# Expert weights of a mixture-of-experts stage in ten 1 MB buffers: four gate and up pairs and two down buffers in place of three sets of three

**Profiler page.** The page is one execution under the profiler, slowest core; times in us unless marked ns, Lnnn a source line. Parts: engine busy times, 40 slices in busy tenths (PEclk is TensorE's granted clock), DMA queues, the critical chain, the costliest instruction groups (busy, mean ns, idle before and its releaser), DMA issues.

```text
span 700.6 us, 7992 instructions
## 1 busy us (share of the span) xinstructions
PE 602.0 (86%) x3068; PEld 474.9 (68%) x3068; DVE 532.4 (76%) x670; ACT 336.1 (48%) x449; POOL 140.8 (20%) x96
## 2 busy tenths in 40 slices
PE   0889999999999979999999999934999998999540
PEld 0369778899887656556678888824788877778430
DVE  1493599999999776998963520698999887888577
ACT  5143124231113655567645311364588787787542
POOL 0002000005994000000222432012032322222300
PEclk9899999999999989999999999975999999999865
DMA  7973855555002100000344400098799999997663
GB/s 283 411 264 111 337 181 181 185 204 203 18 1 86 61 1 0 1 0 1 121 150 164 147 1 1 0 353 310 288 395 413 383 352 352 378 358 271 244 256 150
DMA packets 44188, 133.41 MB, mean 190 GB/s; under 512 B 9328, under 2 KB 18132, under 8 KB 36472
## 3 DMA queue, kind: packets, MB, share of 16 engines
q1 hardware_dynamic: 36552, 121.49, 46.1%
q0 software_dynamic: 5184, 10.50, 4.0%
q10 hardware_dynamic: 2416, 0.92, 0.5%
HBM read 126.96 MB, written 14.32 MB: 202 GB/s over the span
## 4 chain that ended last, share of the span: by engine, by line
PE 47%; DVE 31%; DMA 16%; ACT 3%; issue 2%; SPq 1%; ACTq 0%; DVEq 0%; POOL 0%; POOLq 0%
DMA m_raw<-in_moe_w_down_dram 10%; DVE cy L1502 10%; PE ps L578 8%; PE ps L580 8%; PE ps L579 8%; DMA raw<-in_w_ada_dram 4%; PE ps L889 3%; PE ps L890 2%; PE ps L891 2%; PE ps L742 2%; DVE w_lo L1460 2%; PE ps L560 2%; DVE dn L1644 1%; DVE ss_qk L1617 1%; PE ps L868 1%
## 5 line engine op out<-in xcount | busy, mean ns | idle before, releaser
L1502 DVE SCALAR_TENSOR_TENSOR cy<-cu,tapw,cy 128x655 f32<-128x655 f32 x120 | 114.7, 956 | 3.5
L1920 DVE TENSOR_TENSOR gu_lo<-m_raw,gu_hi 128x2048 fp32r<-128x2048 f32 x36 | 82.2, 2289 | 8.5 <-ACT gu_hi L1222 7.0
L1222 ACT ACTIVATE gu_hi<-m_raw 128x2048 fp32r<-128x2048 f32 x36 | 68.8, 1918 | 17.6 <-DMA m_raw<-in_moe_w_gate_dram 9.0
L1373 POOL TENSOR_TENSOR w_lo<-raw,w_hi 128x2048 fp32r<-128x2048 f32 x7 | 32.8, 4680 | 164.1 <-ACT w_hi L1151 164.1
L889 PE MATMUL ps<-gu_hi,xt_h 128*128 128x512 f32 x136 | 55.8, 410 | 7.6 <-DVE gu_lo L1920 7.6
L578 PE MATMUL ps<-w_hi,mix 128*128 128x512 f32 x140 | 54.9, 392 | 0.0
L580 PE MATMUL ps<-w_hi,mix 128*128 128x512 f32 x140 | 54.5, 390 | 0.0
L579 PE MATMUL ps<-w_lo,mix 128*128 128x512 f32 x140 | 54.5, 389 | 0.0
L890 PE MATMUL ps<-gu_lo,xt_h 128*128 128x512 f32 x136 | 54.1, 398 | 0.0
L891 PE MATMUL ps<-gu_hi,xt_l 128*128 128x512 f32 x136 | 54.1, 398 | 0.0
L618 PE MATMUL ps<-hT,w_hi 128*128 128x320 f32 x160 | 48.7, 312 | 0.0
(11 more groups left out here) (364 smaller groups left out, 1461.2 us busy)
## 6 DMA issues: line engine op xcount, KB each, us to landing
raw<-in_w_ada_dram SPq DMA_DIRECT2D x24, 1024.0 KB, 7.3
m_raw<-in_moe_w_gate_dram SPq DMA_DIRECT2D x18, 1024.0 KB, 9.7
m_raw<-in_moe_w_up_dram SPq DMA_DIRECT2D x18, 1024.0 KB, 13.0
m_raw<-in_moe_w_down_dram SPq DMA_DIRECT2D x18, 1024.0 KB, 14.8
raw<-in_w_in_dram SPq DMA_DIRECT2D x11, 1024.0 KB, 7.1
raw<-in_w_out_dram SPq DMA_DIRECT2D x8, 1024.0 KB, 5.4
h_rows<-h2k SPq DMA_DIRECT2D x5, 512.0 KB, 11.7
ya<-y_rows SPq DMA_DIRECT2D x5, 512.0 KB, 7.6
```

The source lines that it names most:

```text
L1222: act.activation(gu_hi[q][:, :, u * FF:(u + 1) * FF], m_raw[3 * s + u][:, :].rearrange("p (k n) -> p k n", k=KB), ACT.Copy).then_inc((g_hi ...
L1502: ins = dve.scalar_tensor_tensor(out=cy[:, blk, :], in0=cu[:, blk, i:i + CY], scalar=w, in1=cy[:, blk, :], op0=MUL, op1=ADD)
L1920: dve.tensor_tensor(gu_lo[s][:, u, :, :], m_raw[3 * s + u][:, :].rearrange("p (k n) -> p k n", k=KB), gu_hi[q][:, :, u * FF:(u + 1) * FF]. ...
```

**Timings so far.**

| what | us |
|---|---|
| median of three runs | 704.09 |
| the profiled execution's own time | 702.52 |
| span of the profile | 700.6 |
| TensorE busy | 602.0 (86%) |
| VectorE busy | 532.4 (76%) |
| ScalarE busy | 336.1 (48%) |
| gate, up, down chunk, issue to landing, median | 9.7, 13.0, 14.8 |
| `w_out` chunk of 1 MB, issue to landing, median | 5.4 |
| share of the chain that ended last: DMA of down weights | 10% |

**Task.**

```python
hffn = rms_norm(x, p['norm_ffn'][l]) * (1 + sc2) + sh2
x = x + g2 * hier_moe(hffn, l, p)
...
def hier_moe(h, l, p):
    ...  # top group of 4, top 2 experts inside it: gates (T, 16), two of them nonzero in a row
    hid = jax.nn.silu(jnp.einsum('td,edf->tef', x, p['moe_w_gate'][l])) * jnp.einsum('td,edf->tef', x, p['moe_w_up'][l])
    out = jnp.einsum('tef,efd->td', hid * gates[:, :, None].astype(hid.dtype), p['moe_w_down'][l])
    return out.reshape(B, L, D)
...
return rms_norm(x, p['final_norm']), ks, vs
```

**Patch.**

`m_raw` has ten buffers. Eight are four gate and up pairs, so SyncE asks for gate and up of expert i+4 once hidden i is made. Two are down buffers, so it asks for down of i+1 once the down product of i-1 is done. The tenth buffer lies where other tiles of the router stage and the last gate `g2t` lie: the down load of expert 1 waits for the logits, and `g2t` is loaded after the down product of expert 15, ahead of the loads of the loop of extra tiles. The squares of the last stage go to PSUM banks, and the last stage's loads count on the semaphores `tile_moved`.

```diff
@@ -56,7 +56,7 @@
 NTILE = NE + N_OV
 Q1 = NE // 2
 N_LIST1 = NTILE + 2 - NE + NTILE + 2
-SETS = 3
+PAIRS, DOWNS = 4, 2
 
 
 def build(nc, x_prompt, x_sample, cache_k, cache_v, c, c_ctx, w_ada, b_ada, norm_mix, norm_ffn, w_in, w_out,
...
@@ -189,11 +189,11 @@
     iota = rsmall("iota", [P])
     ovf = rsmall("ovf", [N_OV])
 
-    M_SLOT = [R1 + 8192 * n for n in range(5)] + [R2 + 8192 * n for n in range(4)]
+    M_SLOT = [R1 + 8192 * n for n in range(4)] + [R2 + 8192 * n for n in range(4)] + [R1 + 32768, L]
     m_raw = [at(f"m_raw{n}", [CHUNK], o) for n, o in enumerate(M_SLOT)]
-    gu_lo = [at(f"gu_lo{s}", [2, KB, FF], M_SLOT[3 * s], f32r) for s in range(SETS)]
-    assert all(M_SLOT[3 * s + 1] == M_SLOT[3 * s] + 8192 for s in range(SETS))
-    d_lo = [at(f"d_lo{s}", [2, D], M_SLOT[3 * s + 2], f32r) for s in range(SETS)]
+    gu_lo = [at(f"gu_lo{s}", [2, KB, FF], M_SLOT[2 * s], f32r) for s in range(PAIRS)]
+    assert all(M_SLOT[2 * s + 1] == M_SLOT[2 * s] + 8192 for s in range(PAIRS))
+    d_lo = [at(f"d_lo{s}", [2, D], M_SLOT[s], f32r) for s in (2 * PAIRS, 2 * PAIRS + 1, 4)]
     gu_hi = [at(f"gu_hi{q}", [KB, 2 * FF], R, f32r) for q, R in enumerate((RAW, HL))]
     d_hi = [at(f"d_hi{q}", [2, D], RAW + 16384 + 8192 * q, f32r) for q in range(2)]
     xt_h = [at(f"xt_h{q}", [KB, P], HL + 16384 + 8192 * q, f32r) for q in range(2)]
...
@@ -209,10 +209,9 @@
     ht_h = [at(f"ht_h{q}", [2, P], L + 30720 + 2048 * q, f32r) for q in range(2)]
     ht_l = [at(f"ht_l{q}", [2, P], L + 31744 + 2048 * q, f32r) for q in range(2)]
 
-    Y_SLOT = [M_SLOT[n] for n in (0, 1, 2, 6, 7)]
+    Y_SLOT = [M_SLOT[n] for n in (2, 3, 5, 6, 7)]
     ya = [at(f"ya{t}", [D], Y_SLOT[t]) for t in range(TT)]
     yb = [at(f"yb{t}", [D], Y_SLOT[t] + 4096) for t in range(TT)]
-    ysq = [at(f"ysq{s}", [D], M_SLOT[8] + 4096 * s) for s in range(2)]
 
     ident, ones = small("ident", [P]), small("ones", [P])
     vec, tapw = small("vec", [N_ROWS]), small("tapw", [TAPS * 4])
...
@@ -272,13 +271,12 @@
     h2_gain, h2_made, x2T_ps, x2T_made, lg_ps, wrc_step = sems("h2_gain h2_made x2T_ps x2T_made lg_ps wrc_step")
     gsub_made, gexp_made, A_made, rank_ps, gates_made, hot_made, idx_ps, idx_made, np_made, iota_in, xg_clear, destc_made = sems(
         "gsub_made gexp_made A_made rank_ps gates_made hot_made idx_ps idx_made np_made iota_in xg_clear destc_made")
-    m_in = [sem(f"m_in{n}") for n in range(3 * SETS)]
-    hid_made = [sem(f"hid_made{s}") for s in range(SETS)]
+    m_in = [sem(f"m_in{n}") for n in range(2 * PAIRS + DOWNS)]
+    hid_made = [sem(f"hid_made{s}") for s in range(PAIRS)]
     xg_in = [sem(f"xg_in{q}") for q in range(2)]
     y_sent = [sem(f"y_sent{q}") for q in range(2)]
     g_hi, u_hi, gu_split, dh_made, dl_made, xt_ps, xt_hi, xt_lo, gu_ps, sg_made, ht_ps, ht_hi, ht_lo, dn_ps, ys_made, idxc_made = sems(
         "g_hi u_hi gu_split dh_made dl_made xt_ps xt_hi xt_lo gu_ps sg_made ht_ps ht_hi ht_lo dn_ps ys_made idxc_made")
-    ya_in = [sem(f"ya_in{t}") for t in range(TT)]
     ya_scaled, x3_made, yo_made = sems("ya_scaled x3_made yo_made")
 
 
...
@@ -337,9 +335,21 @@
     def mixrow(k):
         return mix1[:, k] if k < 4 else mix2[:, k] if k < 8 else mix2[:, k - 8] if k < 12 else mix1[:, k - 8]
 
-    def raw_set(i):
-
-        return i % SETS if isinstance(i, int) else NE % SETS
+    def gu_set(i):
+
+        return i % PAIRS if isinstance(i, int) else NE % PAIRS
+
+    def gu_count(i):
+
+        return i // PAIRS + 1 if isinstance(i, int) else i - (NE - NE // PAIRS - 1)
+
+    def d_set(i):
+
+        return i % DOWNS if isinstance(i, int) else NE % DOWNS
+
+    def d_count(i):
+
+        return i // DOWNS + 1 if isinstance(i, int) else i - (NE - NE // DOWNS - 1)
 
     def hi_set(i):
 
...
@@ -351,17 +361,14 @@
 
     def down_slot(i):
 
-        return SETS - 1 if not isinstance(i, int) or i == NE else raw_set(i)
-
-    def set_count(i):
-
-        return i // SETS + 1 if isinstance(i, int) else i - (NE - NE // SETS - 1)
-
-    def load_weights(eng, e, q, m):
+        return DOWNS if not isinstance(i, int) or i == NE else d_set(i)
+
+    def load_weights(eng, e, i, m):
 
         at_e = slice(e, e + 1) if isinstance(e, int) else bass.ds(e, 1)
         src = (w_g, w_u, w_d)[m][:, at_e, :, :].rearrange("p a k n -> p (a k) n")
-        eng.dma_start(m_raw[3 * q + m][:, :].rearrange("p (k n) -> p k n", k=KB if m < 2 else 2), src).then_inc(m_in[3 * q + m], 16)
+        n = 2 * gu_set(i) + m if m < 2 else 2 * PAIRS + d_set(i)
+        eng.dma_start(m_raw[n][:, :].rearrange("p (k n) -> p k n", k=KB if m < 2 else 2), src).then_inc(m_in[n], 16)
 
     UNITS = HEADS + KV
 
...
@@ -489,44 +496,47 @@
         load_weights(sp, 1, 1, 1)
         for t in range(2, TT):
             store_rows(t)
+        sp.wait_ge(lg_ps, 3)
         load_weights(sp, 1, 1, 2)
         sp.wait_ge(xg_in[0], 16)
-        for m in range(3):
-            load_weights(sp, 2, 2, m)
-
-        for i in range(NE + 2 - SETS):
-            if i + SETS == NE:
+        for i in range(2, PAIRS):
+            load_weights(sp, i, i, 0)
+            load_weights(sp, i, i, 1)
+
+        for i in range(NE):
+            if i + PAIRS == NE:
                 sp.wait_ge(np_made, 1)
                 extra = sp.value_load(npi[0:1, 0:1], min_val=1, max_val=N_OV)
                 first_e = sp.value_load(tile_e[0:1, NE:NE + 1], min_val=0, max_val=NE - 1)
-            if i + SETS <= NE:
-                sp.wait_ge(hid_made[raw_set(i)], set_count(i))
-                load_weights(sp, i + SETS if i + SETS < NE else first_e, raw_set(i), 0)
-                load_weights(sp, i + SETS if i + SETS < NE else first_e, raw_set(i), 1)
-            if i >= 1:
+            if i + PAIRS <= NE:
+                sp.wait_ge(hid_made[gu_set(i)], gu_count(i))
+                load_weights(sp, i + PAIRS if i + PAIRS < NE else first_e, i + PAIRS, 0)
+                load_weights(sp, i + PAIRS if i + PAIRS < NE else first_e, i + PAIRS, 1)
+            if i >= 1 and i - 1 + DOWNS <= NE:
                 sp.wait_ge(dn_ps, i)
-                load_weights(sp, i - 1 + SETS if i - 1 + SETS < NE else first_e, raw_set(i - 1), 2)
+                load_weights(sp, i - 1 + DOWNS if i - 1 + DOWNS < NE else first_e, i - 1 + DOWNS, 2)
+        sp.wait_ge(dn_ps, NE)
         for cnd in range(2):
             sp.dma_start(g2t[:, cnd, :], row[cnd, 3].partition_broadcast(P)).then_inc(g1_in, 16)
 
         with sp.Fori(0, extra) as r:
             e = sp.value_load(tile_e[0:1, bass.ds(r + (NE + 1), 1)], min_val=0, max_val=NE - 1)
-            sp.wait_ge(hid_made[NE % SETS], r + (NE // SETS + 1))
-            load_weights(sp, e, NE % SETS, 0)
-            load_weights(sp, e, NE % SETS, 1)
+            sp.wait_ge(hid_made[NE % PAIRS], r + (NE // PAIRS + 1))
+            load_weights(sp, e, NE, 0)
+            load_weights(sp, e, NE, 1)
             sp.wait_ge(dl_made, r + (NE + 1))
-            load_weights(sp, e, NE % SETS, 2)
+            load_weights(sp, e, NE, 2)
         sp.wait_ge(y_sent[1], 16 * Q1)
         sp.wait_ge(y_sent[0], extra * 16 + 16 * Q1)
         for t in range(TT):
             for a, y in ((0, ya), (1, yb)):
-                sp.dma_start(y[t][:, :], y_rows[a * TOK + t * P:a * TOK + (t + 1) * P, :]).then_inc(ya_in[t], 16)
+                sp.dma_start(y[t][:, :], y_rows[a * TOK + t * P:a * TOK + (t + 1) * P, :]).then_inc(tile_moved[t], 16)
 
         for t in range(TT):
             sp.wait_ge(yo_made, t + 1)
             sp.dma_start(y_sample[0, t * P:(t + 1) * P, :] if t < LT else y_prompt[0], yb[t][:, :]).then_inc(tile_moved[t], 16)
         for t in range(TT):
-            sp.wait_ge(tile_moved[t], 48)
+            sp.wait_ge(tile_moved[t], 80)
         sp.wait_ge(rows_sent, 64)
         sp.wait_ge(out_sent, 32)
 
...
@@ -1217,15 +1227,15 @@
 
         def gate_up_hi(i, u):
 
-            q, s = hi_set(i), raw_set(i)
-            act.wait_ge(m_in[3 * s + u], 16 * set_count(i))
-            act.activation(gu_hi[q][:, :, u * FF:(u + 1) * FF], m_raw[3 * s + u][:, :].rearrange("p (k n) -> p k n", k=KB),
+            q, n = hi_set(i), 2 * gu_set(i) + u
+            act.wait_ge(m_in[n], 16 * gu_count(i))
+            act.activation(gu_hi[q][:, :, u * FF:(u + 1) * FF], m_raw[n][:, :].rearrange("p (k n) -> p k n", k=KB),
                            ACT.Copy).then_inc((g_hi, u_hi)[u], 1)
 
         def down_hi(i):
-            q, s = hi_set(i), raw_set(i)
-            act.wait_ge(m_in[3 * s + 2], 16 * set_count(i))
-            act.activation(d_hi[q][:, :, :].rearrange("p f n -> p (f n)"), m_raw[3 * s + 2][:, :], ACT.Copy).then_inc(dh_made, 1)
+            q, n = hi_set(i), 2 * PAIRS + d_set(i)
+            act.wait_ge(m_in[n], 16 * d_count(i))
+            act.activation(d_hi[q][:, :, :].rearrange("p f n -> p (f n)"), m_raw[n][:, :], ACT.Copy).then_inc(dh_made, 1)
 
         gate_up_hi(0, 0)
         gate_up_hi(0, 1)
...
@@ -1309,7 +1319,7 @@
             act.wait_ge(x3_made, t + 1)
             if t >= 2:
```

(23 more changed lines are left out.)

**Estimate beforehand.** The prediction took the down-weight loop, closing once per expert at 12.9 us, to bound the expert stage: 704 us before, plus 34 over twelve experts, plus 2 for the late g2t, gives 740 us, range 720 to 757.

**After the run.** The kernel now needs 8.6% more time.

The changed kernel takes 764.84 us, the median of four runs (762.16 to 767.22), against 703.32 us for the kernel before in the same comparison. The ratio is 1.0857, 95% interval 1.082 to 1.0895: 61.5 us slower. The forecast was 740 us, with a range up to 757.

A forecast was written before the change was run, and what follows sets the result against it.

The forecast's parts named there:

- The main cause: Expert stage: with two down buffers the loop through the down chunk's landing closes once per expert, not once in two; 34 us more.
- the size of the landing: Each expert's turn: three chunks (3.15 MB) land an estimated 10.2 us after the first issue, within 12.9 us per expert.
- The other 2.7 us of the turn: Turn outside the landing: 0.45 us of issue, 1.92 split, 0.28 silu and hand-overs, bringing 10.2 to 12.9 us.
- the 0.45 us called issue: Each turn: 0.45 us of issue ahead of the landing, added to the 10.2 us.
- 2 for the start: Inside the 10.2 us: about 2 us from issue to first landing; a lone 2.5 us chunk lands in 5.4.
- 0.7 for the token rows: Inside the 10.2 us: token rows sharing the engines, what is left after 7.5 us of transfer and 2 of start.
- The base that it took the turns from: Kernel before: twelve experts between rows at 503.65 and 624.50 took 120.9 us, 10.07 each.
- After expert 13: End of the expert stage: no gate and up are issued, a down chunk travels alone, and the earlier pace returns.
- The tail: After the last down product: g2t, 1 MB at 422 GB/s, loads ahead of the dummy tile's weights, about 2.5 us more.
- That the early loads give nothing: Gate and up asked for one expert further ahead: no gain that the down loop doesn't take back.
- The squares in banks: Last stage: placing the squares in banks changes nothing on the path.
- The other way that it named: Down chunk lands within 6 us, TensorE's 9.3 us per expert sets pace, about 696 us; faster by over 0.5% given 0.04.

**Why the prediction was wrong.**

**The main cause is the one foreseen.** Silu i is the silu of expert i on ScalarE, and a turn is the time from one silu to the next. With two down buffers the down chunk of expert i+1 can only be asked for in turn i, behind gate and up of i+4, and ScalarE needs it ahead of silu i+1. So landing, split, silu, hidden and issue close a ring once per expert, where with three buffers it closed once in two. Between silu 1 and silu 13 the turn rose from 9.98 to 14.62 us, 55.7 us of the 64.7 that the profile's span grew; the kernel went from 703.3 to 764.8 us. With the third down buffer back and three pairs, all else as changed, the kernel took 708.08 us; with eight buffers, three pairs and two for down, 769.7 in one run; with the changed buffers and the down load issued ahead of the pair, 711.72. The last two say which part counts: the fourth pair is worth nothing in these turns, and it is the down load's late place that costs. The Trainium skill, page "Trainium Kernel Development and Optimization", section Best Practices, says: "Double-buffer for performance: Overlap DMA with compute". The runs agree only in part: with two down buffers the turn was 14.62 us with the late load and 10.31 with the early one.

**The step that failed is the size of the landing.** The prediction put 10.2 us from the first issue of a turn to the landing of its third chunk, and a turn of 12.9 us. From silu 4 on the turn was 14.43, and the landing 11.7. The other 2.7 us of the turn came out as put (14.14 less 11.45 in the turn behind silu 4), though the 0.45 us called issue there is the hidden tile's, up to the first issue (552.64 to 553.09). The 10.2 us were 7.5 at the best rate and 2 for the start, which leaves 0.7 for the token rows. With the token rows of experts 2 and up left out, in one run, the turn from silu 4 on was 13.19, so the three chunks alone take 10.5 us where 9.5 had been put, and the rows add 1.2 where 0.7 had been put. The 2 us for the start are less than its own row gives: a chunk of 2.5 us of transfer that lands in 5.4 has 2.9 us beside its transfer, and 7.5 and 2.9 are 10.4, by this estimate. The run without the rows shows where they lie. In its turn from 552.70 us on, whose landing took 10.2 us, DMA moved only 0.5 MB in the first 2.9 us, which is 1.7 us more than at 422 GB/s; then it kept near the best rate, 388 to 438 GB/s, for 6 us; and the last 0.2 MB took 1.3 us up to the landing, 0.9 more than at the best rate, with the engines 31% busy. This tail had no term. With the rows in, the changed kernel moves 291 GB/s from 6.9 to 8.9 us behind the first issue (560 to 562 us) with the engines 93% busy, where 388 were moved without them, and 298 in the 2.6 us up to the landing, with the engines 76% busy. The first turn was longer still, 16.40 us: its first load was issued 1.83 us after silu 1 (508.55 against 506.72) and its down chunk took 11.85. All in all, 1.7 us a turn times twelve is 20 us, and that carried the time out of the range. The base that it took the turns from, 120.9 us, holds 1.03 us of wait of its second instruction; from silu to silu it is 119.7. The page "DMA: Bandwidth & Descriptors" of the Trainium skill, section Anatomy of one DMA, fits a DMA issued by GpSimd by about 2.0 us and its bytes at 436 GB/s. By it, as an estimate, 3.15 MB take 9.2 us; no run here issues the weights from GpSimd, and the 10.5 us measured without the token rows are longer, so the measurement decides.

**After expert 13** the pace was said to return to before. It did, 9.5 us a turn from silu 13 to 16, but the kernel before did these three in 25.8 us against 28.4. Nearly all of it is in the last turn, 6.99 us before and 9.35 after. In the kernel before, the down split of the extra tile found its chunk landed, and silu 16 stood only behind TensorE's gate and up product, begun 1.2 us behind silu 15 (643.15 against 641.91). In the changed kernel the product began 2.6 us behind silu 15 (703.74 against 701.17), and the split waited 3.60 us for its chunk, until 708.70, with silu 16 behind it. That is 2.6 us that no term held.

**The tail** was said to lose 2.5 us by the late load of the last gate, g2t, ahead of the last weights. From silu 16 to the end the profile is 3.1 us longer. Putting g2t back, in the kernel with three pairs and three down buffers, took the ratio to the kernel before from 1.0059 to 0.9994, and silu 16 to the end from 55.4 to 50.6 us. The term held only the bytes: the up chunk behind g2t landed 9.7 us after its issue and not 7.1. The late g2t load also waits for the last down product, and the last weights stand behind it: they were issued 4.6 us behind silu 16 and not 1.0.

**That the early loads give nothing** held: with three pairs and two down buffers the turn was 14.64, with four pairs 14.62. The squares in banks were said to change nothing, and in the kernel with g2t put back, which has them, the ratio is 0.9994 (0.997 to 1.0017).

**The other way that it named**, a down chunk landing within 6 us of its issue and a time of about 696 us, was far off: the chunk took 10.8 us at the median. Even with the down load issued ahead of the pair it took 8.2.

**What to carry to other kernels.**

Buffers of one stage are not worth the same: follow each kind of chunk from the event that frees its buffer to the instruction that needs it, and take a buffer only from the kind with time to spare. Where a landing becomes part of a ring that closes once a turn, size it from an empty queue, with the slow first microseconds, the tail up to the landing and all other traffic that starts at the same moment, and not from the best rate of a stretch that was never starved. If buffers are few, the order of issue is the cheap remedy: here issuing the tight chunk first was worth 53 us (764.8 to 711.7). Taking the late chunk's wait out of one engine's order is not enough where another engine waits for the same work: with ScalarE's down split put behind silu the kernel still took 737.2 us.

**What the runs showed of the hardware that was not expected.**

TensorE's granted clock follows the new gaps. TensorE is busy up to about 548 us of the changed kernel's span, idle until 553.1, and the granted clock reads 0.89 from 549 to 551 us and 0.50, the 1.2 GHz level, from 551 to 556, well after work has started again; at 558 it is back at 1.00. In the same stretch of turns of the kernel before (silu 1 to 13) it is 1.00 in the mean, and 0.87 in the changed one. It cost nothing on the path here, as the chain in that turn goes through the DMA, but the matmuls behind the gap start 0.43 us apart (555.74, 556.17) where they started 0.23 apart at the full clock (546.13, 546.36). Behind silu 13, where no late chunk follows, the chain does go through such matmuls: TensorE had been idle for 5.02 us, its products start 0.43 us apart from 685.41 to 687.12, and silu 14 waited 1.69 us for them. The Trainium skill, page "TensorE: Matmul & The Clock Gate", section Part 1, has an idle array's clock at the half rate of 1.2 GHz; the trace agrees, with 0.50 from 551 to 553.1 us while TensorE was idle.

Moving the wait of a late chunk behind silu on ScalarE gave back only 27.6 of 61 us (764.8 to 737.2), because VectorE, with its own fixed order, took the wait over: it waited 43.7 us for down splits between 511 and 650 us. Whether changing both orders together would cut the ring was not tried.
